# Compression units two projections apart, and a half unit of weights split behind the first norm

## The diff under test

The raw units stand at other places in the order of the units: two projections lie between two of them instead of one, R0 comes one projection earlier, and R3 still has one projection behind it. Unit 30, within which the first norm is begun, splits only the first half of unit 31's weights ahead; the second half is split when unit 31 begins, behind the norm. All other units split two pieces ahead as before.

```diff
-ORDER1 = [28, 29, 30, 31, 40, 32, 34, "R0", 33, "R1", 35, "R2", 36, "R3", 38, 37, 39]
+ORDER1 = [28, 29, 30, 31, 40, 32, "R0", 34, 33, "R1", 35, 36, "R2", 38, 37, "R3", 39]
...
-    def prep_ahead(u):
-
-        n = 2 * u + 4
+    def prep_ahead(u, loads):
+
+        n = 2 * u + 2 + loads
         while n < len(feed) and feed[n - 1][3]:
             n += 2
         prep_upto(n)
...
-    def unit(parts, nk, src, thin=False, stages=(8,)):
+    def unit(parts, nk, src, thin=False, stages=(8,), ahead=2):
...
         prep_upto(2 * u + 2)
-        prep_ahead(u)
+        prep_ahead(u, ahead)
...
-        unit([(True, True, ev)], KT, X2)
+
+        unit([(True, True, ev)], KT, X2, ahead=1 if t == 30 else 2)
```

## The computation

```python
h = rms_norm(x, norm_mix[l])
z = h @ w_in[l]                       # 41 column tiles of 128
...
def compress_blocks(kraw, pos, w1, w2):
    # kraw (B, 2, 256, 128) -> blocks of 32 positions, stride 16: 15 blocks
    sub = kraw.reshape(bsz, ng, S // CMP_STRIDE, CMP_STRIDE, hd)
    blocks = jnp.concatenate([sub[:, :, :-1], sub[:, :, 1:]], axis=3) + pos
    n_c = blocks.shape[2]
    h = jax.nn.gelu(blocks.reshape(bsz, ng, n_c, CMP_LEN * hd) @ w1)
    return h @ w2                     # done for K (w1 = cmp_k_w1) and for V (cmp_v_w1)
```

## Baseline

| what | value |
|---|---|
| median of 3 runs | 3348.4 us (3342.71 to 3350.47) |
| profiled execution | 3343.38 us, span 3341.5 us |
| TensorE busy | 3291.5 us (99%) |
| VectorE, ScalarE busy | 2160.1 us (65%), 1635.1 us (49%) |
| chain that ended last | TensorE 87%, VectorE 6%, ScalarE 4%, DMA 1% |
| granted TensorE clock, mean | 0.997 |
| weights read from HBM | 600.08 MB |
| two splits of unit 31 on VectorE | begin at 27.07 us; the variance of the norm follows at 29.34 us |

### Profiler output for the unedited kernel

One profiled execution on the slowest core, in us unless ns is written; L12 is line 12 of the kernel. 1 busy time (PEld: TensorE's weight loads), 2 busy tenths in 40 slices (PEclk: granted clock), 3 DMA queues, 4 the chain that ended last, 5 costly groups with the idle time before them and its releaser, 6 DMA issues.

```text
span 3341.5 us, 49036 instructions
## 1 busy us (share of the span) xinstructions
PE 3291.5 (99%) x19302; PEld 2859.7 (86%) x19302; DVE 2160.1 (65%) x3009; ACT 1635.1 (49%) x2765; POOL 953.9 (29%) x890
## 2 busy tenths in 40 slices
PE   8999999999999999999999999999999999999998
PEld 6888887888888888788888888888778888888887
DVE  5657577754576657778774567555777776457654
ACT  4456454543444545555443444444555544444443
POOL 2424243210132223347330023222336431013221
PEclk9999999999999999999999999999999999999999
DMA  6544445755555553555555555554454555555554
GB/s 233 195 149 164 163 163 174 247 190 189 189 189 194 186 184 130 160 157 182 189 191 195 184 191 189 193 188 166 136 168 164 184 190 194 187 191 188 190 191 143
DMA packets 187419, 605.52 MB, mean 181 GB/s; under 512 B 36501, under 2 KB 41477, under 8 KB 187190
## 3 DMA queue, kind: packets, MB, share of 16 engines
q1 hardware_dynamic: 187190, 602.39, 54.2%
HBM read 600.08 MB, written 8.00 MB: 182 GB/s over the span
## 4 chain that ended last, share of the span: by engine, by line
PE 87%; DVE 6%; ACT 4%; issue 1%; DMA 1%; POOL 0%; DVEq 0%; POOLq 0%; SPq 0%; ACTq 0%
PE ps L1641 86%; DVE wl L2239 3%; ACT wh L1987 1%; ACT sS L2083 1%; PE ps L1644 1%; DVE sS L2243 1%; DMA wt<-in_w_in 1%; ACT sS L2072 0%; ACT tA L1987 0%; DVE x L2247 0%; DVE den L2381 0%; DVE xr L2239 0%; ACT x L1987 0%; ACT ua L1987 0%; DVE qa L2247 0%
## 5 line engine op out<-in xcount | busy, mean ns | idle before, releaser
L1641 PE MATMUL ps<-x,wh 128*128 128x512 f32 x4880 | 1725.8, 398 | 16.7 <-DVE x L2247 13.6
L2239 DVE TENSOR_TENSOR wl<-wt,wh 128x1024 fp32r<-128x1024 f32 x1098 | 1470.8, 1371 | 285.9 <-ACT wh L1987 271.2
L1641 PE MATMUL ps<-x,wl 128*128 128x256 f32 x4880 | 1363.9, 279 | 0.0
L1987 ACT ACTIVATE wh<-wt 128x1024 fp32r<-128x1024 f32 x1098 | 1110.8, 1053 | 221.7 <-PE ps L1641 190.6
L1641 PEld LDWEIGHTS ps<-x,wh 128*128 128x128 f32 x4880 | 917.7, 188 | 232.7 <-DVE wl L2239 12.7
L1641 PEld LDWEIGHTS ps<-x,wl 128*128 128x128 f32 x4880 | 922.6, 189 | 0.4
L1641 PE MATMUL ps<-ua,wh 128*128 128x512 f32 (+1 forms) x2432 | 835.9, 389 | 8.9 <-DVE xr L2239 5.1
L2239 DVE TENSOR_TENSOR tB<-ps,tA 128x256 f32<-128x256 f32 x497 | 206.9, 421 | 790.6 <-ACT tA L1987 790.1
L1987 ACT ACTIVATE tA<-ps 128x256 f32<-128x256 f32 x497 | 187.5, 380 | 1045.6 <-PE ps L1641 1041.0
L1641 PE MATMUL ps<-ua,wl 128*128 128x256 f32 x2368 | 663.2, 280 | 0.0
L1641 PEld LDWEIGHTS ps<-ua,wh 128*128 128x128 f32 x2432 | 452.0, 188 | 108.4 <-issue 6.4
(11 more groups left out here) (235 smaller groups left out, 1625.2 us busy)
## 6 DMA issues: line engine op xcount, KB each, us to landing
wt<-in_w_up SPq DMA_DIRECT2D x384, 512.0 KB, 3.9
wt<-in_w_down SPq DMA_DIRECT2D x384, 512.0 KB, 4.6
wt<-in_w_in SPq DMA_DIRECT2D x202, 512.0 KB, 4.4
wt<-in_w_o SPq DMA_DIRECT2D x64, 512.0 KB, 4.3
wt<-in_w_out SPq DMA_DIRECT2D x32, 512.0 KB, 4.4
wt<-in_wkv SPq DMA_DIRECT2D x16, 512.0 KB, 4.0
wt<-in_cw SPq DMA_DIRECT2D x8, 512.0 KB, 4.9
wt<-in_wq SPq DMA_DIRECT2D x8, 512.0 KB, 3.7
```

Of the source, the lines that this page charges most:

```text
L1641: return eng.matmul(o, l, r, start=start, stop=stop, skip_group_check=True)
L1987: return eng.activation(o, i, ACT.Copy, **kw)
L2239: return eng.tensor_tensor(o, a, b, op)
```

## On the chip

The kernel needs nearly the same time, 0.2% less.

Over 20 runs of each kernel the median went from 3348.68 us to 3342.06 us, 6.6 us less. The ratio is 0.998, with a 95% interval of 0.9973 to 0.9986, so the kernel is faster by 0.14% to 0.27%.

What follows compares the result with a forecast made beforehand. TensorE, 99% busy, was taken to bound the kernel before and after. 5.95 us between compression units plus 0.47 us at the norm gave 6.4 us less, 3342.0 us, range 3338.5 to 3346.0.

Steps and rivals of the forecast that it cites:

- The main cause: Second to fourth compression unit: loads issued only when a compression unit released its buffers, so TensorE waited 1.17 and 2.71 us.
- the term of 5.95 us: Second to fourth compression unit: 19.67 us for two pairs of unit and projection against 13.72 us undisturbed, 5.95 us to gain.
- How a late load became 2.71 us: Before the third compression unit: TensorE waits 2.71 us for ScalarE's bank-freeing copy, which stands behind a split.
- The clock: After the 2.71 us wait: granted clock averages 0.83; this slow stretch was expected to go with the waits.
- The rival of bandwidth: Second to fourth compression unit: loads cannot go faster at all, stretch still 18 us or more; no chance given.
- The norm: At the first norm: moving the split behind the variance frees a 0.47 us wait for denominators; up to 0.3 us returns.
- the slack: After each compression unit: a burst of four loads, weights needed some 8 us later against 5.58 us of landing.
- The feared side: Bunched projections starve a later split twice, adding waits of 1.17 and 2.71 us and slow clock: about 3354 us, chance 0.05.

## Review

### Why the prediction was right, and where it was thin

The forecast was 3342.0 us, 6.4 us less, within 0.2% as the likeliest class; measured were 3342.06 us, 6.6 us less, just under 0.2%. That the two times lie within 0.06 us is luck: the runs of one kernel spread over 11 us, and the interval of the ratio allows 4.7 to 9.0 us. Of its steps:

**The main cause: raw weights held the buffers that the next projection's loads needed.** The forecast put 5.95 us on waits of TensorE between the second and the fourth compression unit, and blamed loads that could start only when a compression unit let its buffers go. The compression's weights are used as they land, without a split. With the old order kept and only these weights given space of their own (eight pieces more), that stretch fell from 19.67 to 14.02 us and the kernel took 3344.9 us against 3350.22 us (ratio 0.9983, interval 0.9973 to 0.9994). With the new order alone, and the five buffers as they were, it took 3343.34 us (ratio 0.998, 0.997 to 0.9989), and its trace is 5.20 us shorter from unit 31 to the first place behind the moved units where both traces do the same. So the mechanism held, and the term of 5.95 us was 0.3 to 0.75 us too large by the traces. The 13.72 us at which it set two undisturbed pairs of compression unit and projection were 14.02 us: the first of them holds four small matmuls that the pair taken as the measure lacks (67.14 to 67.50 us before, 0.36 us).

**How a late load became 2.71 us.** The copy that frees the compression's bank is an instruction of ScalarE and stood behind a split of the next weights, which waited for a load. In the trace of before the split begins at 71.68 us, after 1.66 us of waiting for the load, the copy at 72.91 us, and TensorE's next compression unit at 73.24 us:

```profile
71.68 1.06 ACT L1987 ACTIVATE wh<-wt 128x1024 fp32r<-128x1024 f32 x1 [1.66 <-DMA wt<-in_w_in]
72.64 0.36 ACT L1987 ACTIVATE vsl<-ps 128x256 f32<-128x256 f32 x1
72.91 0.19 ACT L1987 ACTIVATE sS<-ps 128x30 f32<-128x30 f32 x1
```

The Trainium skill, page "PSUM — Partial Sum Buffer", section "Engine vs sequencer instructions", states that the queue of ScalarE is strictly first in, first out; by that rule a copy whose input is ready waits all the same, and these rows agree. With the second compression in a bank of its own, 4.35 us of the stretch were gone (15.32 us against 19.67), with the splits about as late as before (1.08 us of waiting for one, against 1.17). That kernel was timed once (3346.01 us), so this reading rests on its trace alone. With two projections between two compression units the copy runs 7.5 us before it is needed.

**The clock.** From 70 to 80 us the granted clock averaged 0.83 before. The low part followed the wait of 2.71 us: in 73.2 to 78 us the clock averaged 0.64, between the two levels of 0.5 (1.2 GHz) and 1.0 (2.4 GHz).

```profile
73.20:78.00 4.80, 4.76 (x44) 4.06 (x45) 1.13 (x2) 0.17 (x1) 0.72 (x1) 0.64 0.62 219
```

In the four kernels without that wait 70 to 80 us had 1.00; in the one other that kept it, with only the split behind the norm moved, 0.83. So the low clock came with the idle time, as the forecast took it to be. From the third to the fourth compression unit are 8.39 us with it, and 6.76 us with the weights in space of their own; with the two waits, 1.17 and 2.71 us, these 1.63 us are nearly all of the 5.65 us by which the stretch fell from 19.67 to 14.02 us.

**The rival of bandwidth.** It would have left the waits in place. With the compression's weights in space of their own the loads moved 364 GB/s over 10 us, above the 306 GB/s that a compression unit and a projection need. The Trainium skill, page "DMA: Bandwidth & Descriptors", section "Specifications", gives about 358 GB/s as the HBM limit of a core; the measured 364 GB/s lies 2% above that, and either is above the need.

**The norm.** Of the split moved behind the norm, forecast were 0.47 us of wait that go and up to 0.3 us that come back. With this part alone the wait went, unit 31 began 0.63 us earlier and 0.20 us came back as a wait for the moved split; but in the old order the rest was lost as well, and where the traces do the same again this one is 1.02 us behind. Its timing, 0.9994 (0.9983 to 1.0004), cannot tell it from zero, so a gain from this part alone is not shown. With the new order unit 31 begins at 31.50 us with the split moved and at 32.46 us without; 0.64 us of this is the wait for the denominators, and no wait for the moved split shows.

**The thin step: the slack.** The forecast said that the weights after a burst of four loads are needed some 8 us later, against 5.58 us to land. Loads in the new order took up to 8.3 us, as the view of the seven issued from 48 to 62 us has it:

```profile
DMA to landing us min/median/max: 3.3/6.0/8.3
```

ScalarE still waited 4.00 and 1.51 us for loads, and the first split of the projection behind the second compression unit ended about 1.5 us before TensorE began that projection (60.6 against 62.11 us). The waits left TensorE, not the kernel. The feared side, splits that starve again, was nearer than the text had it.

### What to carry to other kernels

A piece that is used as it landed holds its load buffer until TensorE is done with it, whereas one that is first split frees it early; when both share a ring, space them so that the loads that wait for the held buffers have a whole unit's time, or give the held pieces space that is idle at that stage. Look for the short copy that stands behind a load-bound instruction on the same engine: here 0.19 us of ScalarE cost TensorE 2.71 us and then its clock. And a saving of 0.2% is better read from one stage of two traces than from two totals, between marks that have the same work ahead of them: the first GELU is no such mark here, as four matmuls of the compression (0.61 us) lie ahead of it in the old order and behind it in the new.

### What the runs showed of the hardware that was not expected

TensorE's own pace is not the same in all executions, nor throughout one, at a granted clock of 1.00. A projection unit of 32 matmuls with nothing to wait for takes 5.55 us in one stretch and 5.65 us in another. From evacuation to evacuation on ScalarE, in the kernel before and then after:

```profile
101.01 0.38 ACT L1987 ACTIVATE tA<-ps 128x256 f32<-128x256 f32 x1 [2.39 <-PE ps L1641]
106.56 0.38 ACT L1987 ACTIVATE tA<-ps 128x256 f32<-128x256 f32 x1 [3.27 <-PE ps L1641]
```

```profile
95.17 0.38 ACT L1988 ACTIVATE tA<-ps 128x256 f32<-128x256 f32 x1 [2.59 <-PE ps L1642]
100.82 0.38 ACT L1988 ACTIVATE tA<-ps 128x256 f32<-128x256 f32 x1 [3.26 <-PE ps L1642]
...
106.65 0.38 ACT L1988 ACTIVATE tA<-ps 128x256 f32<-128x256 f32 x1 [2.09 <-PE ps L1642]
...
112.20 0.38 ACT L1988 ACTIVATE tA<-ps 128x256 f32<-128x256 f32 x1 [2.66 <-PE ps L1642]
```

These are 5.55 us before; after, the first pair lies 5.65 us apart and the second, a little later, 5.55 us. Over the whole profiled execution TensorE was busy for 3301.0 us after and 3291.5 us before, on the same 19302 matmuls, which is 9.5 us more and outweighs the saving; that is why the profiled execution of the faster kernel took longer, and it goes with the spread of the runs (3335.91 to 3347.26 us after). What sets the pace stays open: no run was made for it.
